# Four more weight buffers, the fourth z block inside the last V projection, Ln reading the sums itself, and the embedding's norm on VectorE and ScalarE

**Profiler page.** One profiled execution on the slowest core, in us unless ns is written; L12 is line 12 of the kernel. 1 busy time (PEld: TensorE's weight loads), 2 busy tenths in 40 slices (PEclk: granted clock), 3 DMA queues, 4 the chain that ended last, 5 costly groups with the idle time before them and its releaser, 6 DMA issues.

```text
span 229.1 us, 3835 instructions; the slowest of 8 cores (224.4 to 229.1 us)
## 1 busy us (share of the span) xinstructions
PE 217.6 (95%) x1572; PEld 201.1 (88%) x1572; DVE 109.2 (48%) x209; ACT 77.1 (34%) x149; POOL 63.5 (28%) x48
## 2 busy tenths in 40 slices
PE   8499999999999999999999999999799999999994
PEld 2299998999989988969899889998799978989994
DVE  0279892995165050542220269925445252239542
ACT  3578734503060123534230047304031431132411
POOL 2336910599135007638012008100000000112220
PEclk9859999999999999999999999999999999999999
DMA  6998995894688400114203093425980190895511
GB/s 108 236 367 231 303 252 173 202 268 174 185 277 191 173 1 0 41 53 135 77 0 92 0 248 122 152 63 141 279 311 6 20 314 5 223 303 210 169 69 52
DMA packets 14721, 35.65 MB, mean 156 GB/s; under 512 B 2784, under 2 KB 6880, under 8 KB 14576
## 3 DMA queue, kind: packets, MB, share of 16 engines
q1 hardware_dynamic: 14704, 35.41, 52.0%
HBM read 34.08 MB, written 1.44 MB: 155 GB/s over the span
## 4 chain that ended last, share of the span: by engine, by line
PE 84%; DMA 8%; DVE 4%; ACT 1%; issue 1%; SPq 1%; DVEq 0%
PE wide L517 15%; PE wide L518 14%; PE wide L519 14%; PE wide L543 7%; PE bank L543 6%; PE wide L807 5%; PE wide L784 4%; PE wide L600 3%; PE bank L623 3%; DMA w_raw<-w_out 3%; DMA x_first<-xT 3%; DMA w_raw<-w_in 2%; PE bank L612 2%; PE wide L796 1%; PE bank L579 1%; PE bank L769 1%
## 5 line engine op out<-in xcount | busy, mean ns | idle before, releaser
L517 PE MATMUL wide<-x_hi,w_hi 128*128 128x384 f32 (+1 forms) x208 | 69.8, 336 | 4.2 <-DVE x_lo L1220 2.6
L518 PE MATMUL wide<-x_lo,w_hi 128*128 128x384 f32 (+1 forms) x208 | 67.4, 324 | 0.0
L519 PE MATMUL wide<-x_hi,w_lo 128*128 128x384 f32 (+1 forms) x208 | 67.2, 323 | 0.0
L517 PEld LDWEIGHTS wide<-x_hi,w_hi 128*128 128x128 f32 x208 | 40.1, 193 | 7.2 <-issue 5.0
L518 PEld LDWEIGHTS wide<-x_lo,w_hi 128*128 128x128 f32 x208 | 40.2, 193 | 0.0
L519 PEld LDWEIGHTS wide<-x_hi,w_lo 128*128 128x128 f32 x208 | 40.0, 192 | 0.0
L1147 POOL TENSOR_TENSOR w_lo<-w_raw,w_hi 128x1024 fp32r<-128x1024 f32 x8 | 20.6, 2575 | 38.4 <-ACT w_hi L919 38.2
L1210 POOL TENSOR_TENSOR tail<-tail 128x288 f32<-128x288 f32 x4 | 3.2, 792 | 62.2 <-ACT tail L1006 62.2
L543 PEld LDWEIGHTS bank<-x_gained,w_raw 128*128 128x128 f32 x128 | 16.3, 190 | 3.3 <-issue 3.1
L543 PE MATMUL bank<-x_gained,w_raw 128*128 128x144 f32 x128 | 17.4, 289 | 1.4 <-DMA w_raw<-w_in 1.4
L784 PE MATMUL wide<-z,w_raw 128*128 128x144 f32 x128 | 17.1, 289 | 1.1 <-DMA w_raw<-w_out 0.6
(11 more groups left out here) (209 smaller groups left out, 299.7 us busy)
## 6 DMA issues: line engine op xcount, KB each, us to landing
w_raw<-w_in SPq DMA_DIRECT2D x24, 512.0 KB, 5.9
w_raw<-w_out SPq DMA_DIRECT2D x8, 512.0 KB, 7.8
w_raw<-w_gate SPq DMA_DIRECT2D x8, 512.0 KB, 8.7
w_raw<-kb_cache SPq DMA_DIRECT2D x4, 512.0 KB, 6.3
w_raw<-vb_cache SPq DMA_DIRECT2D x4, 512.0 KB, 6.8
x_first<-xT SPq DMA_DIRECT2D x3, 520.0 KB, 7.0
early<-xT SPq DMA_DIRECT2D x2, 520.0 KB, 11.6
tail<-w_ple SPq DMA_DIRECT2D x1, 1024.0 KB, 6.1
```

The costliest lines, as they stand in the source:

```text
L517: pe.matmul(out, hi, x_hi[:, k, columns], start=start, stop=False)
L518: pe.matmul(out, hi, x_lo[:, k, columns], start=False, stop=False)
L519: return pe.matmul(out, lo, x_hi[:, k, columns], start=False, stop=stop)
```

**Old kernel.**

| | us |
|---|---|
| median of 3 executions | 232.27 (231.09 to 232.72) |
| profiled execution, its own time | 230.9 |
| its span on the slowest core, core 1 | 229.1 |
| spans of the other cores | 224.4 to 228.7 |
| TensorE busy | 217.6 (95%) |
| VectorE, ScalarE, GpSimd busy | 109.2, 77.1, 63.5 |

**Computes.**

```python
h = rms_norm(x, pre_norm_g)
qA, kA, vA, zA, qB, kB, vB, zB = split(h @ w_in)
oA = window_attention(qA, kA, vA, sinks)             # 8 heads, with sinks and ALiBi
oB = diff_out(diff_attention(qB, kB, vB, lambda))    # 4 heads, two softmax maps, per-head RMSNorm
mix = concat(oA * silu(zA), oB * silu(zB)) @ w_out
x = x + rms_norm(mix, post_norm_g)                   # this x is h in the kernel's tail
x = x + sigmoid(x @ w_gate) * rms_norm(p @ w_ple, ple_norm_g)
```

**Change tried.** Four blocks (`out5`, `out7`, `gate0`, `gate2`) leave the ring and get buffers of their own in the space of the split x, loaded after `v3` together with the embedding's inputs. `zb3` is multiplied after five of the eight steps of `v3`, and its SiLU moves with it; the PSUM places are dealt out again. `Rsqrt.guess` can take the logarithm from the sums, with scale and bias, and the mean is computed beside it. The first unit of the embedding is multiplied ahead of the last head's transposition. `h` is made in five parts, the first two of one block each. ScalarE multiplies the embedding by its gain, VectorE adds its squares and does its last multiplication, and `gate1` comes ahead of the embedding's sums. The squares of `out6` and `out7` are taken one by one.

```diff
@@ -67,6 +68,8 @@
           + ["k1", "v1", "za0", "za1", "k2", "k3", "za2", "v2"] + [f"kc{i}" for i in range(4)]
           + ["v3", "za3", "zb0", "zb1"] + [f"vc{i}" for i in range(4)] + ["zb2", "zb3"]
           + [f"out{j}" for j in (0, 2, 4, 6, 1, 3, 5, 7)] + [f"gate{j}" for j in (0, 2, 1, 3, 4, 5, 6, 7)])
+EXTRA = ("out5", "out7", "gate0", "gate2")
+RING = [b for b in BLOCKS if b not in EXTRA]
 OUTS_FIRST = (0, 2, 4, 6)
 LN_EXP, SIGMOID = 6, 2
...
@@ -78,7 +81,8 @@
         ("s10", 1, 1, 1), ("s11", 0, 1, 1), ("k2", 1, 1, 2), ("k3", 0, 1, 2), ("smp", 1, 1, 2), ("s20", 0, 1, 1),
         ("s21", 1, 1, 1), ("v2", 0, 1, 2), ("s30", 1, 1, 1), ("s31", 0, 1, 1), ("v3", 1, 1, 2)]
 
-PAIRS = [("mix0", 0, 0, 2), ("mix1", 1, 0, 2), ("mix2", 2, 0, 2), ("mix3", 3, 0, 2), ("sub", 4, 1, 0), ("subs", 5, 1, 0),
+PAIRS = [("mix0", 0, 0, 2), ("mix1", 1, 0, 2), ("mix2", 2, 0, 2), ("mix3", 3, 0, 2), ("own", 4, 1, 1),
+         ("sub", 5, 1, 0), ("subs", 4, 1, 0),
          ("ple0", 4, 1, 2), ("ple1", 5, 1, 2), ("ple2", 0, 1, 2), ("ple3", 1, 1, 2),
          ("gate0", 2, 0, 0), ("gate1", 3, 0, 0), ("gate2", 4, 0, 0), ("gate3", 5, 0, 0), ("gate4", 0, 0, 0)]
 BANKS = [(name, i % 2, 0 if name[0] == "z" else 1, taken) for i, (name, taken) in enumerate(
@@ -86,8 +90,8 @@
      ("t0a", 1), ("t0b", 1), ("o0", 1), ("ta0a", 1), ("ta0b", 1), ("za2", 1), ("oa0", 1),
      ("v1a", 1), ("v1b", 1), ("v1s", 1), ("ta1a", 1), ("ta1b", 1), ("oa1", 1),
      ("t1a", 1), ("t1b", 1), ("o1", 1), ("za3", 1), ("tsa", 1), ("tsb", 1), ("tsc", 1), ("t2a", 1), ("t2b", 1),
-     ("zb0", 1), ("zb1", 1), ("os", 2), ("zb2", 1), ("zb3", 1), ("post", 2), ("v2a", 1), ("v2b", 1), ("v2s", 1),
-     ("o2", 1), ("t3a", 1), ("t3b", 1), ("v3s", 1), ("v3a", 1), ("v3b", 1), ("own", 1), ("picked", 1), ("o3", 0),
+     ("zb0", 1), ("zb1", 1), ("os", 2), ("zb2", 1), ("post", 2), ("v2a", 1), ("v2b", 1), ("v2s", 1), ("zb3", 1),
+     ("o2", 1), ("t3a", 1), ("t3b", 1), ("v3s", 1), ("v3a", 1), ("v3b", 1), ("picked", 1), ("o3", 0),
      ("last", 0), ("mixsum", 0), ("plesum", 0)])]
 
 
@@ -165,9 +169,12 @@
     def mean(self, dve, total, part=slice(None)):
         dve.tensor_scalar(self.v[:, part], total, 1.0 / self.width, self.eps, ALU.mult, ALU.add).then_inc(self.by_dve, 1)
 
-    def guess(self, act):
-        act.wait_ge(self.by_dve, self.parts)
-        act.activation(self.s, self.v, ACT.Ln).then_inc(self.by_act, 1)
+    def guess(self, act, total=None, eps_sb=None):
+        if total is None:
+            act.wait_ge(self.by_dve, self.parts)
+            act.activation(self.s, self.v, ACT.Ln).then_inc(self.by_act, 1)
+        else:
+            act.activation(self.s, total, ACT.Ln, scale=1.0 / self.width, bias=eps_sb).then_inc(self.by_act, 1)
         act.wait_ge(self.by_act, 1)
         act.activation(self.y, self.s, ACT.Exp, scale=-0.5).then_inc(self.by_act, 1)
 
...
@@ -213,6 +220,7 @@
         gates, mix, h, ple = (tail_tile(KT, NOWN) for _ in range(4))
         mix_square, ple_square = tail_tile(KT, NOWN), tail_tile(KT, NOWN)
         normed = tail_tile(BH + 1, P)
+        extra = {b: tail_tile(KT, P) for b in EXTRA}
         mix_r, ple_r = ([tail_tile(NOWN) for _ in range(4)] for _ in range(2))
 
         w_raw = [mk.sb(f"w_raw{s}", [P, KT * P]) for s in range(SLOTS)]
...
@@ -342,21 +352,22 @@
         pe_blocks = [b for b in BLOCKS if b not in SPLIT and b not in GATES_FIRST]
 
         def slot_of(b):
-            return BLOCKS.index(b) % SLOTS
+            return RING.index(b) % SLOTS
 
         def block(b):
-            return w_raw[slot_of(b)][:].rearrange("p (k c) -> p k c", k=KT)
+            return extra[b] if b in EXTRA else w_raw[slot_of(b)][:].rearrange("p (k c) -> p k c", k=KT)
 
         def wait_block(eng, b):
-            i = BLOCKS.index(b)
-            eng.wait_ge(block_in[i % SLOTS], 16 * (i // SLOTS + 1))
+            if b in EXTRA:
+                eng.wait_ge(extra_in[b], 16)
+            else:
+                i = RING.index(b)
+                eng.wait_ge(block_in[i % SLOTS], 16 * (i // SLOTS + 1))
 
         def wait_released(eng, b):
 
             if b in SPLIT:
                 eng.wait_ge(w_lo_done, SPLIT[b] + 1)
-            elif b in GATES_FIRST:
-                eng.wait_ge(first_gates, GATES_FIRST.index(b) + 1)
             else:
                 eng.wait_ge(block_used, pe_blocks.index(b) + 1)
 
...
@@ -436,8 +447,8 @@
 
             def load_block(i):
                 if i >= SLOTS:
-                    wait_released(sp, BLOCKS[i - SLOTS])
-                sp.dma_start(w_raw[i % SLOTS][:], sources[BLOCKS[i]]).then_inc(block_in[i % SLOTS], 16)
+                    wait_released(sp, RING[i - SLOTS])
+                sp.dma_start(w_raw[i % SLOTS][:], sources[RING[i]]).then_inc(block_in[i % SLOTS], 16)
 
             def load_x(k):
                 if k >= NX:
...
@@ -497,12 +508,14 @@
                 wide.ready(sp, "v3")
                 sp.dma_start(w_p, w_ple).then_inc(ple_in, 16)
                 sp.dma_start(p_emb, pT).then_inc(ple_in, 16)
+                for b in EXTRA:
+                    sp.dma_start(extra[b].rearrange("p k c -> p (k c)"), sources[b]).then_inc(extra_in[b], 16)
                 sp.dma_start(x_own, xT[:, :, OWN]).then_inc(x_own_in, 16)
 
-            for i in range(SLOTS, len(BLOCKS)):
+            for i in range(SLOTS, len(RING)):
                 load_block(i)
-                if BLOCKS[i] in after:
-                    after[BLOCKS[i]]()
+                if RING[i] in after:
+                    after[RING[i]]()
             for n, these in enumerate(Y_PARTS):
                 sp.wait_ge(y_ready, n + 1)
                 sp.dma_start(yT[:, these, :], y[:, these, :]).then_inc(y_out, 16)
...
@@ -710,12 +723,12 @@
 
                 row = 2 * DSEQ
                 bank.out(pe, f"v{BH - 1}s")
-                bank.free(pe, "own")
+                pair.free(pe, "own")
                 for n in range(BH):
                     rows = slice(n * row, (n + 1) * row)
-                    last = pe.matmul(bank.at("own")[rows, 0:P], turned_s[:, OWN_B // P, rows], own_b[:, n * P:(n + 1) * P],
+                    last = pe.matmul(pair.at("own")[rows, 0:P], turned_s[:, OWN_B // P, rows], own_b[:, n * P:(n + 1) * P],
                                      start=True, stop=True)
-                last.then_inc(bank.full("own"), 1)
+                last.then_inc(pair.full("own"), 1)
 
             def turn_sample_window():
 
...
@@ -776,6 +789,8 @@
                 if j % 2 == 0 and parts[0] == 0:
                     pair.free(pe, unit)
                 wait_block(pe, f"out{j}")
+                if j == KT - 1:
+                    pe.wait_ge(last_squared, 1)
                 for k in parts:
                     if j == 0 and k == 0:
                         pe.wait_ge(merged_a, 1)
@@ -868,8 +883,8 @@
             gate_block("zb1")
             average_caches()
             gate_block("zb2")
-            gate_block("zb3")
             head_block("v3", {2: [lambda: turn_sample_window()], 3: [lambda: turn_v(2)], 4: [lambda: turn_own(2)],
+                              5: [lambda: gate_block("zb3")],
                               6: [lambda: average(2)], 7: [lambda: turn(3)]})
 
             wide.out(pe, "s31")
@@ -886,6 +901,7 @@
             average(3, [(4, turn_normed_sample)])
             for j in OUTS_FIRST:
                 merge_part(j, range(AG, KT - 1))
+            embed(0)
             turn_normed_last()
             for j in OUTS_FIRST:
                 merge_part(j, [KT - 1])
@@ -894,19 +910,19 @@
 
             for j in range(2):
                 add_squares("mixsum", mix_square, mix_added, 2, j)
-            for j in (KT - 2, KT - 1):
-                add_squares("mixsum", mix_square, mix_squared, KT // 2, j)
-            for i in range(KT // 2):
+            for n, j in enumerate((KT - 2, KT - 1)):
+                add_squares("mixsum", mix_square, last_squared, n + 1, j)
+            for i in range(1, KT // 2):
                 embed(i)
 
             gate_first()
+            gate(1)
             for j in range(2):
                 add_squares("plesum", ple_square, ple_added, 2, j)
             for j in (KT - 2, KT - 1):
                 add_squares("plesum", ple_square, ple_squared, KT // 2, j)
-            for j in range(KT):
-                if j not in (0, 2):
-                    gate(j)
+            for j in range(3, KT):
+                gate(j)
 
         @program.scalar
         def _(act):
@@ -1005,9 +1021,16 @@
 
                 act.activation(squares_to[:, 2 * i:2 * i + 2, :], both(unit), ACT.Square).then_inc(squared_by, 1)
 
-            def square_ple(i):
-                pair.ready(act, f"ple{i}")
-                square_pair(f"ple{i}", i, ple_square, ple_squared)
+            def embedded(i):
+                unit = f"ple{i}"
+                pair.ready(act, unit)
+                square_pair(unit, i, ple_square, ple_squared)
+                for j in (2 * i, 2 * i + 1):
```

(109 more changed lines are left out.)

**Forecast.** TensorE, busy 95% of the span, was taken to bound the kernel; 2.0 us of waits for weights and 0.2 us of the wait for h sum to 2.2 us, with a little more possible: 229.8 us, range 228.4 to 231.4.

**Outcome.** Run time went down by 1.5%.

| | before | after |
|---|---|---|
| median, beside each other | 232.02 us (231.09 to 232.72) | 229.03 us (228.77 to 229.49) |
| ratio, 95% interval | | 0.985 (0.982 to 0.988) |
| span of the slowest core in the profile | 229.1 | 227.3 |
| span of the fastest core in the profile | 224.4 | 225.0 |
| TensorE busy, share of the span | 95% | 95% |

The changed kernel is 3.0 us faster. The slowest core is another one now (core 2), so two spans can't be subtracted stage by stage. What can be held together is a stretch with a common start: from TensorE's first multiplication of the scores of head 3 (the first on `wide<-k_near,qb` after 148 us) to the end of the span.

What follows compares the result with a forecast made beforehand.

Steps and rivals of the forecast that it cites:

- waits for weights: TensorE ahead of the fourth z block and the last output blocks: 1.4 + 0.6 = 2.0 us won, 2.1 us on another core.
- the wait for h: Chain from the sums to h, under the embedding's multiplications: 0.2 us won.
- The main step: TensorE's idle time for weights still landing or waiting for a slot goes: 2.0 us on one core, 2.1 on another.
- The norm and h: Sums to h: norm saves a 0.31 us operation; embedding cover falls from 4.1 to about 3.1 us; 0.2 us counted.
- that transposition: Transposition of the last head on TensorE: it keeps its wait.
- GpSimd out of VectorE's way: Two VectorE operations beside GpSimd's additions, 0.9 to 1.06 us each, take 0.46 us.
- The embedding's last multiplication on VectorE: Embedding's final multiplication on VectorE: some 1.8 us, ending before the gates need it.
- The SiLU inside the projection: Fourth z block's SiLU ends about 0.7 us before VectorE takes the projection's values; 3 us later would mean about 233 us.
- The surplus over the profiled execution: Measured median 1.4 us above the profiled execution: probably partly longer transfer waits, so a little more than 2.2 us may go.

**Why the prediction was right.**

The time before was 232.0 us beside the changed kernel's 229.0. Forecast were 229.8 us, within 228.4 to 231.4, from three terms: 2.0 us of waits for weights, 0.2 us of the wait for h, and 0.3 us because the other executions probably wait longer than the profiled one. The main step, that TensorE's waits for weights go and the time with them, held; the sizes are partly luck. A "stretch" below runs from TensorE's first multiplication of the scores of the last head to the end of a core's span. Point by point:

**The main cause: single cores waited for weights, and the slowest core counts.** In the kernel before, TensorE waited 1.4 us for the fourth z block on one core, 1.6 on another, and up to 1.6 us for output blocks on a third, while two of the eight cores waited for neither. The stretches took 73.1 to 76.1 us. The core with the 1.6 us before the z block, which the prediction didn't use (core 7, span 228.7 us):

```profile
PE bank L543 <- DMA w_raw<-w_in: 1.6, 1, 1.6
PE wide L784 <- DMA w_raw<-w_out: 0.8, 1, 0.8
```

The z block moved and the buffers added, with nothing else changed, made this 73.1 us on all eight cores and the kernel 2.0 us faster (229.07 against 231.10 us, ratio 0.993, interval 0.990 to 0.996). With the z block moved alone the kernel took 229.58 us, with the buffers alone 230.04. The norms, h and the embedding alone made no difference that can be told (230.72 us, ratio 1.002, interval 0.998 to 1.005), with four cores still waiting. So the transfer waits carry most of the gain. The mean core would tell only half of it: with the two transfer edits the mean span of a core fell from 226.8 to 225.8 us, that of the slowest core from 229.3 to 227.3 us.

**Why the z block waited.** Its load was issued at 157.5 us, when the z block two before it gave up its ring place, and landed 5.7 us later; ahead of it TensorE had only some 4.3 us of work (the cached values and one z block, 157.4 to 161.8 us on core 1). Inside the projection it is multiplied at 171.2 us, some 8 us behind the z block before it (which ends at 163.1 us, both on core 2), with no wait. The chain of waits of the kernel before (core 1) and the timeline of TensorE after (core 2):

```profile
157.45 5.70 DMA w_raw<-w_in
163.16 0.14 issue
163.29 2.20 PE bank L543 x16
```

```profile
171.16 2.12 PE L556 MATMUL bank<-x_gained,w_raw 128*128 128x144 f32 x16
```

**Why the output blocks waited.** Places in the ring for the last two of them came free when the first two output blocks were finished, from 193.9 us on, and they were needed from 198.6 us on. The queue's timeline shows it, before and after; after, the same blocks (`tail<-w_out`) are issued at 181.1 us, some 13 us earlier, into x's space:

```profile
193.93 0.81 SPq L440 DMA_DIRECT2D w_raw<-w_out  x2
```

```profile
181.07 2.24 SPq L512 DMA_DIRECT2D tail<-w_out  x2
```

**The waits were read too small.** The prediction took them from the rows of the matrix multiplications: 1.4 us for the z block and 0.6 us for the output blocks on core 1. The distances between fixed points say 1.6 and 1.1 us: the 72 multiplications behind the last head's SiLU took 10.2 us (193.41 to 203.60) with two transfer waits of 0.3 us each, and take 9.06 us without. That is 2.7 us on core 1, and its stretch of 75.8 us is 2.7 us above that of a core without such a wait. The kernel still gained only the 2.0 us that were forecast for this term, and that is luck: in the profiled execution with both edits, where the waits were gone, a core that came to the scores of the last head 0.8 us later (154.0 us, against 153.3 on core 1 before) was the slowest. The profile models the ends of multiplications, and here the rows of the multiplications left out some 0.5 us of the 1.1. The weight loads on the same core show 1.0 us for the same two waits, which is nearer:

```profile
PEld wide L784 <- DMA w_raw<-w_out: 1.0, 2, 0.5
```

**The norm and h: 0.2 us forecast, 0.4 us measured on every core without transfer waits (73.1 to 72.7 us), and no difference that could be told in the time of these parts alone.** By the chains with the two transfer edits alone and with the whole change, 0.28 us come from the sums of `mix`: the last square is taken for one block (0.29 us) instead of a pair (0.41), so the multiplications for the sums no longer wait for it and take 0.99 us in one piece instead of 0.49 + 0.77. The prediction had left this out. Some 0.17 us come from the shorter way to h, worked out from 5.17 us with four embedding units under it against 4.02 us with three, a unit being 0.98 us. About 0.1 us is lost before: TensorE waits 0.6 us ahead of the transposition of the first three heads instead of 0.2 + 0.3 us. The first embedding unit, moved ahead of the last head's transposition, covered no wait there: 0.54 us of wait follow that transposition with it and without it, as the prediction said. Reading the sums with a bias makes the logarithm slower, 0.28 us instead of 0.19 to 0.20 on three columns (the norm of the first three heads), and there the mean had been ready early, so nothing was won. The Trainium skill, "ScalarE: Activation LUTs", section "What ACT_TABLE_LOAD costs", states that each pointer operand of an ACTIVATE adds about 93 ns; the 0.08 to 0.09 us here agree.

**GpSimd out of VectorE's way.** The prediction said that two operations of 0.9 and 1.06 us would take 0.46. They did. In the kernel before:

```profile
207.35 0.79 POOL L1210 TENSOR_TENSOR tail<-tail 128x288 f32<-128x288 f32 x1 [4.97 <-ACT tail L1006]
207.54 0.91 DVE L1511 TENSOR_TENSOR tail<-tail 128x288 f32<-128x288 f32 x1
208.33 0.79 POOL L1210 TENSOR_TENSOR tail<-tail 128x288 f32<-128x288 f32 x1 [0.19 <-ACT tail L1006]
208.38 1.06 DVE L1508 TENSOR_TENSOR tail<-tail 128x288 f32<-128x288 f32 x1
```

After, nothing of GpSimd runs there:

```profile
207.05 0.45 DVE L1539 TENSOR_TENSOR tail<-tail 128x288 f32<-128x288 f32 x1
207.60 0.46 DVE L1542 TENSOR_TENSOR tail<-tail 128x288 f32<-128x288 f32 x1
```

Each slowed operation ends 0.31 or 0.32 us after GpSimd's addition and takes 0.46 us alone, so most of it ran only after that addition had ended. The Trainium skill, "SBUF — State Buffer", section "SBUF: two separate sides", says that the port pair which the two engines share is an exclusive lock, taken also by a VectorE operation with two SBUF inputs against a GpSimd operation that reads SBUF, and the other blocks. By that rule, the trace agrees in the main: GpSimd's addition started first both times, but 0.31 us are less than the 0.46 us of a whole operation. No run changed this part alone. The chain from the sums to h became 1.15 us shorter in all (5.17 to 4.02 us), and all but 0.17 us of that paid for the 0.98 us of cover that it lost with the embedding unit moved ahead of the sums.

**The embedding's last multiplication on VectorE** was put at 1.8 us; it took 1.36 us (2.6 us on GpSimd before) and ended long before the last gate. **The SiLU inside the projection**, the strongest way to a slower kernel, was put at 0.7 us of margin; 0.83 us were left on every core, and no wait came of it.

**The surplus over the profiled execution.** The prediction took part of the 1.4 us between the median before and the profiled execution for longer transfer waits and added 0.3 us for it. The later series of the kernel before had medians of 231.1 and 230.8 us, so the first median was a high one. How much of its excess was waits isn't known, and no run shows the 0.3 us.

**What stays open.** With all of the change the kernel was 3.0 and 2.9 us faster in two series, with the transfer parts alone 2.0 us in one. The 0.9 to 1.0 us between are more than the 0.4 us that the stretch gives. The rest may be the start of the kernel, which differs by up to 3 us between the cores (the stretch begins at 150.7 to 154.5 us); the intervals overlap, and a direct comparison of the two was not run.

**To carry to other kernels.**

Read the waits of every core, not of the slowest alone: a wait for a transfer that some cores show and others don't counts even where the mean core hardly has it, because one late core sets the time. Here 2.7 to 3.0 us on the three longest stretches were worth 2.0 us of the time; the rest went to the next slowest core. A gain of 0.4 us made on all cores could not be told in the time while those waits varied. When a small block behind short work waits for its buffer's reload, put it inside a long stretch of work that needs no new data, or load into space that has just died. Take the size of a TensorE wait from the weight loads or from the distance between fixed points, not from the multiplications' row alone, and look which core comes next once it is gone.

**What was not expected of the hardware.**

With the same instructions the eight cores reach the scores of the last head at times 2 to 3 us apart (152.3 to 154.5 us in the first profile of the changed kernel, 150.7 to 153.4 us in the second). The difference comes from waits at the start, while x is still being loaded and split: the core that comes last waits 4.4 us in all for the two halves of x, the first one 2.3 us. The waits of TensorE up to 150 us, on core 2 and then on core 5 of the first profile of the changed kernel:

```profile
PE wide L530 <- DVE x_lo L1245: 3.6, 1, 3.6
PE wide L530 <- ACT x_hi L1056: 0.8, 1, 0.8
```

```profile
PE wide L530 <- DVE x_lo L1245: 1.7, 1, 1.7
PE wide L530 <- ACT x_hi L1056: 0.6, 1, 0.6
```

With the second part equal on all cores to 0.2 us, this start now decides which core is the slowest.

Neighbouring cores also trade time with each other. In 22 executions of the kernel before, the spans of cores 0 and 1, 2 and 3, 4 and 5, 6 and 7 go against each other: when one is longer, the other is shorter, with correlations of -0.82, -0.87, -0.90 and -0.86 (of other pairs -0.35 to 0.42); the longer span of a pair averages 228.3 us, the shorter 225.3. With the buffers alone, and with the norms, h and the embedding alone, exactly one core of each such pair waited for the z block, in each case the one that had come later to the scores of the last head. In the six microseconds when that block was due (158 to 164 us of each core's own span), core 1, which waited 1.8 us with the norms, h and the embedding alone, moved 214 GB/s, and core 0 beside it 371. This looks as if the transfers of the two cores of a pair compete, but no run tested it.
